# Second layer of a hybrid decoder: attention steps fed into an output projection that runs token tile by token tile

## The chip, the cores and the metric

The kernel runs on the 8 NeuronCores of one Trainium2 chip. Each core computes its own part of the batch and writes its own outputs; no core waits for another. The metric is the device time of the slowest core in microseconds. The profile shows one execution on one core, the slowest of that execution (core 5).

## The reference

The program is one inference step of a two-layer decoder trunk: 4 prompts of 2048 tokens, 32 sample sequences of 8 new tokens each, width 2048. What matters here is the second layer:

```python
q, k, v, qm = attn_project(hp, attn_w_in[j])              # 1536 q, 256 k, 256 v, 512 qm columns
a = swa_prompt(q, k, v, attn_sinks[j])                    # 24 heads of 64, window 128, one sink per head
op = jnp.concatenate([a, cross_attention(qm, mk, mv)], axis=-1) @ attn_w_out[j]
...
q, k, v, qm = attn_project(hs, attn_w_in[j])              # the sample group
kk = jnp.concatenate([cache_win_k[j], k], axis=1)         # 128 cached keys + 8 new ones
vv = jnp.concatenate([cache_win_v[j], v], axis=1)
a = band_attention(q, kk, vv, attn_sinks[j], valid)
os_ = jnp.concatenate([a, cross_attention(qm, cache_mem_k[i], cache_mem_v[i])], axis=-1) @ attn_w_out[j]
xp = xp + op
xs = xs + os_
```

`cross_attention` has 4 heads of 128 over 256 memory tokens. After it comes a SwiGLU feed-forward block of width 5632, and at the end of the trunk a last norm.

## The kernel before

A core has half a prompt (1024 tokens) and 4 sample sequences (32 tokens), with a halo in front. Activations lie transposed, features on the 128 partitions and tokens in the free dimension: `xT` holds the residual stream in float32, `mixT` in bfloat16 what a projection reads or writes (chunks 0 to 11 are the window heads, 12 to 15 the cross-attention heads). The whole program is one list of items, written out in program order; `Prog` (L24) follows every buffer and puts the waits in. Each engine runs its own instructions strictly in that order.

**Weights** come in blocks of 256 columns (1 MB in bfloat16) by DMAs that POOL issues (`win`, L425) into four slots. A load is issued up to four items ahead, and it waits until the matmuls of the item that last used its slot are done. All DMAs that POOL issues stand in one queue, `q0`.

**Layer 1** (L804) goes in four stages:

1. The input projection in three token tiles `T1` of 512, 512 and 160 columns (`proj_tile`, L810): a norm, then 10 weight blocks. `mm16` (L369) is 16 matmuls into one PSUM bank.
2. Attention. One unit is one head of one block of 128 prompt tokens, or one head of one sample sequence. A unit has 8 parts, s0 to s7 (L454 to L517): scores on TensorE, maximum on VectorE, exp on ScalarE, normalization on VectorE, transposition on TensorE, copy on ScalarE, P times V on TensorE, copy on VectorE. `attn_steps` (L519) pipelines them: step t runs s7 of unit t-7, s6 of unit t-6 and so on to s0 of unit t, so a step is the work of one unit, and n units take n + 7 steps.
3. The output projection `out_proj` (L623): 8 weight blocks; each is used for the three token tiles `T1m` of 512, 512 and 32 columns before the next one. VectorE adds the result into `xT` (L634).
4. The feed-forward block.

Stages 1 and 2 overlap through a feed: `start_feed(steps, every)` (L357) hands out one attention step after every so many matmuls of `mm16` (`tick`, L351), and `flush_feed` runs what is left. Steps 0 to 71 (blocks 0 to 2) go into the second projection tile at one per 5 matmuls, steps 72 to 167 (blocks 3 to 6) into the third at one per 4. Steps 168 to 294 (block 7 and the 96 units of the sample sequences) and the 55 steps of the cross-attention (`xattn`, L597: 32 prompt units, then 16 sample units) are run with nothing between them, and then the output projection.

Before the first of the four heads of a sample sequence, `prep` (L607) fetches that sequence's cached memory keys and values with two POOL DMAs (`cmk`, `cmv`, 256 KB each) into one shared buffer `cmkst` and four value buffers. Eight transposes on TensorE and four copies turn the keys round.

While a feed is on, PSUM's eight banks are split (`set_pools`): 5, 6, 7 for projections and for `prep`, 0, 1, 2 for scores, 3 and 4 for transposes and P times V. The first layer feeds its cross-attention into its projection tiles in the same way and calls the same `xattn` and `prep`.

Of the kernel before, what the change touches and what calls it, by code (L numbers as in the profile page):

```python
# [194 lines left out]
def build():  # L195
# [98 lines left out]
    POOLS = {"G": list(range(8)), "S": list(range(8)), "PT": list(range(8)), "O": list(range(8)), "KV": [3, 4, 5, 6, 7]}  # L294
    bk = {"G": 0, "S": 0, "PT": 0, "O": 0, "KV": 0}
# [6 lines left out]
    def bank(pool="G"):  # L302
        if pool != "KV" and POOLS[pool] == POOLS["G"]:
# [9 lines left out]
    def item(comp, ld=None):  # L313
        items.append((ld, comp))
# [282 lines left out]
    def xattn(l, blocks):  # L597
        units = []
# [5 lines left out]
        for s in range(4):  # L604
# [32 lines left out]
    def cache_prep(_):  # L637
# [3 lines left out]
        for s in range(4):  # L641
# [10 lines left out]
            DMA("sp", [(owvs_d[s, 0:120, :], cwv[s, 8:128, :])], [], ["owvs%d" % s], "owvs%d" % s)  # L652

# [150 lines left out]
    def layer1():  # L804
# [90 lines left out]
        tiles = [collect(lambda ti=ti, a=a, b=b: proj_tile(ti, a, b)) for ti, (a, b) in enumerate(T1)]  # L895
        units = []
        for i in range(8):
            c0 = C_MAIN + 128 * i
            for g in range(4):
                for hh in (0, 2, 4, 1, 3, 5):  # L900
# [4 lines left out]
                    units.append(attn_unit(128, mixT.ap[p0:p1, c, c0:c0 + 128], mixT.r(c, (c0, c0 + 128)), KT.ap[p0:p1, g, i * 128:(i + 2) * 128],  # L905
                                           KT.r(g, (i * 128, (i + 2) * 128)), 256, maskb[:, 1 if i == 0 else 0, :], h, vch,
                                           mixT.ap[p0:p1, c, c0:c0 + 128], mixT.r(c, (c0, c0 + 128)), p0, p1))
        for s in range(4):
            c0 = C_SAMP + 8 * s
            for g in range(4):  # L910
                for hh in (0, 2, 4, 1, 3, 5):
                    h = 6 * g + hh
                    c, par = h // 2, h % 2
                    p0, p1 = par * 64, par * 64 + 64
                    vch = [(sVc.ap[:, s, g * 128:(g + 1) * 128], sVc.r(s), 0, 128), (sVn.ap[:8, s, g * 128:(g + 1) * 128], sVn.r(s), 128, 8)]
                    units.append(attn_unit(8, mixT.ap[p0:p1, c, c0:c0 + 8], mixT.r(c, (c0, c0 + 8)), sKT.ap[p0:p1, s, g, :], sKT.r(s, g), 136,
# [10 lines left out]
        for c in steps[168:]:  # L927
            item(c)
# [138 lines left out]
```

How the kernel before makes its waits and increments, by code:

```python
        def run(eng_name, eh):  # L87
            waited = {}
            for o in ops:
                if o["eng"] != eng_name:
                    continue
                need = {}
                for j in o["deps"]:
                    p = ops[j]
                    key = ("d", p["dma"]) if p["dma"] is not None else ("e", p["eng"])
                    if p["sv"] > need.get(key, 0):
                        need[key] = p["sv"]
                for key, v in need.items():
                    if waited.get(key, 0) >= v:
                        continue
                    waited[key] = v
                    sem = dsem[key[1]] if key[0] == "d" else esem[key[1]]
                    eh.wait_ge(sem, v)
                if o["fn"] is None:
                    continue
                ins = o["fn"](eh)
                if o["dma"] is not None:
                    if not isinstance(ins, (list, tuple)):
                        ins = [ins]
                    assert len(ins) == o["ndma"], (len(ins), o["ndma"])
                    for x in ins:
                        x.then_inc(dsem[o["dma"]], 16)
                elif o["sig"]:
                    ins.then_inc(esem[eng_name], 1)
```

## Time and profile before

| What | us |
|---|---|
| two timed runs | 3896.22 and 4035.02 |
| their median | 3965.62 |
| the profiled execution, its own time | 3896.51 |
| its span on the slowest core | 3894.9 |
| spans of the other cores | 3861.2 to 3890.4 |
| TensorE busy | 3423.5 (88%) |
| VectorE busy | 1467.8 (38%) |
| ScalarE busy | 704.3 (18%) |

A span runs from the core's first instruction to its last; 1.6 us of the execution's time lie around it. Busy shares are averages over stages with very different limits, so the stage that the change touches has to be read by itself: the stretches by time, the order of instructions on an engine in a short window, and the waits in brackets behind a row. PE stands for TensorE, PEld for its weight loads, DVE for VectorE, ACT for ScalarE, POOL for GpSimd. Spans of matmuls overlap in these rows; what one costs in a stream is the distance from one start to the next.

### The profile page before, as it was taken

The numbers are of one execution on the slowest core, as the hardware profiler recorded it, in microseconds if no ns is written. First come the engines' busy times: TensorE is split into PE (matmuls) and PEld (weight loads), VectorE is DVE, ScalarE is ACT, GpSimd is POOL, SyncE is SP. The second block draws the span as 40 slices with busy tenths as digits, with TensorE's granted clock in tenths as the row PEclk, the third lists the DMA queues.
The fourth block names the chain that finished last, engine by engine and source line by source line (L and its number), as shares of the span: only waits on it lengthen the run. The fifth ranks groups of instructions, "written<-read, shape, count | busy, mean of one in ns | idle before, by whom it ended". The sixth has DMA issues, their size and how long they took to land.

```text
span 3894.9 us, 61298 instructions; the slowest of 8 cores (3861.2 to 3894.9 us)
## 1 busy us (share of the span) xinstructions
PE 3423.5 (88%) x21228; PEld 1778.2 (46%) x21228; DVE 1467.8 (38%) x3563; ACT 704.3 (18%) x2085; POOL 452.5 (12%) x538
## 2 busy tenths in 40 slices
PE   4679885497999999699998898988899999999995
PEld 3424334343555555355554355554344444444442
DVE  1222323224333333033334467874333333333334
ACT  1111212112000000000001356672200000000003
POOL 0012222200011111111100000000101111111100
PEclk8779896788999999899998898757899999999996
DMA  8679999944466656555655762603546666566632
GB/s 148 135 76 129 106 125 115 126 65 46 55 66 66 66 66 65 54 66 66 66 66 72 88 91 37 83 2 50 55 55 71 72 75 76 66 76 73 69 44 89
DMA packets 716034, 293.63 MB, mean 75 GB/s; under 512 B 523844, under 2 KB 690180, under 8 KB 712982
## 3 DMA queue, kind: packets, MB, share of 16 engines
q0 software_dynamic: 708896, 263.22, 62.3%
q1 hardware_dynamic: 6840, 26.50, 2.1%
q8 instruction: 180, 2.95, 0.3%
q14 instruction: 118, 0.97, 0.1%
HBM read 541.74 MB, written 12.12 MB: 142 GB/s over the span
## 4 chain that ended last, share of the span: by engine, by line
PE 78%; DMA 10%; DVE 5%; ACT 3%; issue 3%; POOL 1%; ACTq 0%; SPq 0%; DVEq 0%; POOLq 0%
PE bank L317 76%; DMA sb_slot<-conv_w_in 6%; PE bank L320 2%; ACT sb_rb L323 2%; DMA sb_ra<-xe 2%; DVE sb_ra L332 2%; DMA sb_rb<-cmk 1%; DVE sb_rb L420 1%; ACT sb_ptr L323 1%; DVE sb_rb L332 1%; DMA sb_ra<-mem 1%; DVE sb_st L475 0%; DVE sb_ra L347 0%; DMA sb_rc<-cwk 0%; POOL sb_slot L341 0%
## 5 line engine op out<-in xcount | busy, mean ns | idle before, releaser
L317 PE MATMUL bank<-sb_ra,sb_slot 128*128 128x512 bf16 (+2 forms) x9984 | 1609.6, 321 | 18.3 <-DVE sb_ra L332 18.2
L317 PE MATMUL bank<-sb_rb,sb_slot 128*128 128x512 bf16 (+4 forms) x7136 | 1243.3, 332 | 117.8 <-DMA sb_slot<-conv_w_in 97.4
L317 PEld LDWEIGHTS bank<-sb_ra,sb_slot 128*128 128x128 bf16 x9984 | 805.1, 97 | 820.5 <-issue 32.5
L317 PEld LDWEIGHTS bank<-sb_rb,sb_slot 128*128 128x128 bf16 x7136 | 617.9, 100 | 695.6 <-issue 168.9
L326 DVE TENSOR_TENSOR sb_rx<-sb_rx,bank 128x512 f32<-128x512 f32 (+2 forms) x1152 | 616.5, 544 | 352.9 <-PE bank L317 310.4
L326 DVE TENSOR_TENSOR sb_rb<-sb_rc,bank 128x512 bf16<-128x512 f32 (+2 forms) x264 | 143.7, 544 | 1205.3 <-PE bank L317 1205.3
L323 ACT ACTIVATE sb_rc<-bank 128x512 f32<-128x512 f32 (+7 forms) x363 | 169.4, 468 | 2180.6 <-PE bank L317 2044.5
L341 POOL DMA_DIRECT2D sb_slot<-w_gate x88 | 100.7, 1144 | 1179.6 <-PE bank L317 1179.6
L320 PE MATMUL bank<-sb_ident,sb_ra 128*128 128x128 f32 (+3 forms) x380 | 81.4, 386 | 111.0 <-DMA sb_ra<-xe 69.1
L317 PE MATMUL bank<-sb_rb,sb_onesb 128*128 128x512 bf16 (+4 forms) x272 | 110.8, 423 | 75.6 <-ACT sb_rb L323 70.1
L323 ACT ACTIVATE sb_rb<-sb_rx 128x512 bf16<-128x512 f32 (+3 forms) x240 | 115.5, 514 | 328.2 <-PE bank L317 288.5
L323 ACT ACTIVATE sb_er<-bank,sb_st 128x257 bf16<-128x257 f32 (+3 forms) x388 | 172.0, 443 | 3.6 <-DVE sb_st L484 1.7
L323 ACT ACTIVATE sb_ptr<-bank 128x256 bf16<-128x256 bf16 (+2 forms) x484 | 138.7, 286 | 178.7 <-DVE sb_st L484 57.1
L475 DVE TENSOR_REDUCE sb_st<-bank 128x1 f32<-128x257 f32 (+3 forms) x388 | 152.2, 393 | 5.8 <-PE bank L317 1.2
L317 PE MATMUL bank<-sb_ptr,sb_rc 128*128 128x128 bf16 (+1 forms) x712 | 107.7, 225 | 37.3 <-ACT sb_ptr L323 33.6
L341 POOL DMA_DIRECT2D sb_slot<-conv_w_in x96 | 109.6, 1145 | 200.9 <-PE bank L317 172.9
L329 DVE TENSOR_SCALAR sb_pr<-sb_er,sb_st 128x256 bf16<-128x256 bf16 (+2 forms) x388 | 115.8, 299 | 42.7 <-DVE sb_st L484 1.4
L320 PEld LDWEIGHTS bank<-sb_ident,sb_ra 128*128 128x128 f32 (+3 forms) x380 | 67.7, 205 | 123.9 <-issue 122.6
L320 PE MATMUL bank<-sb_identb,sb_pr 128*128 128x128 bf16 (+2 forms) x776 | 113.6, 220 | 3.7 <-DVE sb_pr L329 1.2
L341 POOL DMA_DIRECT2D sb_slot<-w_down x44 | 32.8, 746 | 710.9 <-PE bank L317 710.9
L317 PE MATMUL bank<-sb_rc,sb_ra 64*128 64x256 bf16 (+2 forms) x356 | 105.6, 298 | 6.3 <-ACT sb_er L323 3.1
L347 DVE CAST sb_ra<-bank 64x128 bf16<-64x128 f32 (+3 forms) x388 | 93.8, 242 | 35.5 <-PE bank L320 19.8
(74 smaller groups left out, 1413.7 us busy)
## 6 DMA issues: line engine op xcount, KB each, us to landing
sb_slot<-w_gate POOLq DMA_DIRECT2D x88, 512.0 KB, 8.4
sb_slot<-w_up POOLq DMA_DIRECT2D x88, 512.0 KB, 10.4
sb_slot<-w_down POOLq DMA_DIRECT2D x44, 1024.0 KB, 8.3
sb_slot<-conv_w_in POOLq DMA_DIRECT2D x72, 512.0 KB, 17.3
sb_slot<-attn_w_in POOLq DMA_DIRECT2D x30, 1024.0 KB, 9.4
sb_slot<-conv_w_in POOLq DMA_DIRECT2D x24, 1024.0 KB, 21.4
sb_ra<-xe SPq DMA_DIRECT2D x9, 1024.0 KB
sb_slot<-w_mem_kv POOLq DMA_DIRECT2D x8, 1024.0 KB, 21.4
```

The source lines that it names most:

```text
L317: P.op("pe", lambda e: e.matmul(out, lhsT=lhsT, rhs=rhs, start=start, stop=stop), r=r, w=w)
L320: P.op("pe", lambda e: e.transpose(out=out, in_=in_, identity=idn), r=r, w=w)
L323: P.op("act", lambda e: e.activation(out=out, in_=in_, func=func, **kw), r=r, w=w)
L326: P.op(eng, lambda e: e.tensor_tensor(out=out, in0=in0, in1=in1, op=op), r=r, w=w)
L329: P.op(eng, lambda e: e.tensor_scalar(out=out, in0=in0, scalar1=s1, scalar2=None, op0=op0), r=r, w=w)
L332: P.op("dve", lambda e: e.scalar_tensor_tensor(out=out, in0=in0, scalar=scalar, in1=in1, op0=op0, op1=op1), r=r, w=w)
L341: P.op(eng, lambda e: [e.dma_start(out=o, in_=i) for o, i in pairs], r=r, w=w, dma=key, ndma=len(pairs))
L347: P.op(eng, lambda e: e.tensor_copy(out=out, in_=in_), r=r, w=w)
L420: P.op("dve", lambda e: e.reciprocal(out=rr.ap[:, :n], in_=rr.ap[:, :n]), r=rr.r(), w=rr.r())
L475: P.op("dve", lambda e: e.tensor_reduce(out=stt[:nq, 1:2], in_=sin, axis=AX.X, op=ALU.max, negate=True), r=sres_in, w=sres)
```

## The change

The output projection of layer 1 becomes three passes, one per token tile (`out_proj_tile`): each pass loads all 8 weight blocks, so there are 24 loads in place of 8. The matmuls and additions are the same ones in another order. The attention steps that ran by themselves are put elsewhere:

- The list of units is reordered: blocks 0 to 6, the cross-attention of prompt blocks 0 to 3, block 7, the cross-attention of blocks 4 to 7, the window units of the samples, the cross-attention of the samples. It is one pipeline of 336 units and 343 steps.
- Steps 72 to 190 (119 in place of 96) go into the third projection tile, one per 3 matmuls in place of 4.
- Steps 191 to 230 (40) go into the first pass of the output projection, one per 6 matmuls of 512 columns.
- Steps 231 to 342 (112) go into its second pass, one per 2 matmuls.
- The third pass (32 columns) has no feed.
- `prep` takes its PSUM bank from a new pool `X` that holds bank 7 alone, in both layers; layer 1's projections keep banks 5 and 6 while a feed is on.

```diff
-    POOLS = {"G": list(range(8)), "S": list(range(8)), "PT": list(range(8)), "O": list(range(8)), "KV": [3, 4, 5, 6, 7]}
+    POOLS = {"G": list(range(8)), "S": list(range(8)), "PT": list(range(8)), "O": list(range(8)), "KV": [3, 4, 5, 6, 7], "X": [7]}
...
-    def xattn(l, blocks):
+    def xattn(l, blocks, with_sample=True):
...
-                    bt, br = bank()
+                    bt, br = bank("X")
...
+    def out_proj_tile(W, a, b):
+        for db in range(8):
+            def comp(s, db=db):
+                Ws = s_in[s]
+                for dd in range(2):
+                    d = 2 * db + dd
+                    bt, br = bank()
+                    mm16(bt[:, :b - a], br, lambda kc: Ws.ap[:, kc, dd * 128:(dd + 1) * 128], lambda kc: mixT.ap[:, kc, a:b],
+                         lambda kc: Ws.r() + mixT.r(kc, (a, b)))
+                    TT("dve", xT.ap[:, d, a:b], xT.ap[:, d, a:b], bt[:, :b - a], ALU.add, xT.r(d, (a, b)) + [br], xT.r(d, (a, b)))
+            item(comp, win(W, db * 256))
...
+        for i in range(7):
+            units += swa_block(i)
+        units += xattn(1, [(C_MAIN + 128 * i, 128) for i in range(4)], False)
+        units += swa_block(7)
+        units += xattn(1, [(C_MAIN + 128 * i, 128) for i in range(4, 8)], False)
+        units += swa_sample()
+        units += xattn(1, [], True)
         steps = attn_steps(units)
         items.extend(tiles[0])
-        set_pools([5, 6, 7], [0, 1, 2], [3, 4], [3, 4])
+        set_pools([5, 6], [0, 1, 2], [3, 4], [3, 4])
         start_feed(steps[0:72], 5)
         items.extend(tiles[1])
         flush_feed()
-        start_feed(steps[72:168], 4)
+        start_feed(steps[72:191], 3)
         items.extend(tiles[2])
         flush_feed()
-        for c in steps[168:]:
-            item(c)
-        set_pools([5, 6, 7], [0, 1, 2], [3, 4], [3, 4])
-        attn_run(xattn(1, [(C_MAIN + 128 * i, 128) for i in range(8)]))
+        start_feed(steps[191:231], 6)
+        out_proj_tile(awout, *T1m[0])
+        flush_feed()
+        start_feed(steps[231:], 2)
+        out_proj_tile(awout, *T1m[1])
+        flush_feed()
         set_pools(list(range(8)), list(range(8)), list(range(8)), list(range(8)))
-        out_proj(awout, T1m)
+        out_proj_tile(awout, *T1m[2])
         ffn(1, T1m)
```

How instructions move is seen at three places. First TensorE, at the window units of the sample sequences. In the kernel before, a step is P times V (`sb_ptr`), two transposes (`sb_pr`), scores, mask and sink, and the next step stands right behind it:

```order
L317 MATMUL bank3<-sb_ptr0,sb_rc 128x8 x2
L320 MATMUL bank3<-sb_identb,sb_pr0 128x8
L320 MATMUL bank3<-sb_identb,sb_pr0 8x8
L317 MATMUL bank2<-sb_rc,sb_ra 8x136
L317 MATMUL bank2<-sb_maskb,sb_identb 8x136
L317 MATMUL bank2<-sb_snk,sb_identb 8x1 x2
L317 MATMUL bank4<-sb_ptr1,sb_rc 128x8 x2
L320 MATMUL bank4<-sb_identb,sb_pr1 128x8
```

In the changed kernel the same steps stand in the second pass of the output projection, with two of its matmuls (`sb_ra,sb_slot`) between one step and the next:

```order
L317 MATMUL bank5<-sb_ra,sb_slot2 128x512 x2
L317 MATMUL bank4<-sb_ptr1,sb_rc 128x8 x2
L320 MATMUL bank4<-sb_identb,sb_pr1 128x8
L320 MATMUL bank4<-sb_identb,sb_pr1 8x8
L317 MATMUL bank0<-sb_rc,sb_ra 8x136
L317 MATMUL bank0<-sb_maskb,sb_identb 8x136
L317 MATMUL bank0<-sb_snk,sb_identb 8x1 x2
L317 MATMUL bank5<-sb_ra,sb_slot2 128x512 x2
L317 MATMUL bank3<-sb_ptr0,sb_rc 128x8 x2
```

No row of the step itself has changed; the 512-column matmuls are what stood behind all attention before.

Second POOL's queue of DMAs at the end of layer 1's attention. In the kernel before, all four fetches of cached memory stand together behind the first four weight loads:

```order
L341 DMA sb_slot2<-attn_w_out 128x16x256
L341 DMA sb_slot3<-attn_w_out 128x16x256
L341 DMA sb_rb<-cmk 128x2x512
L341 DMA sb_rb<-cmv 128x2x512
L341 DMA sb_rb<-cmk 128x2x512
L341 DMA sb_rb<-cmv 128x2x512
L341 DMA sb_rb<-cmk 128x2x512
L341 DMA sb_rb<-cmv 128x2x512
L341 DMA sb_rb<-cmk 128x2x512
L341 DMA sb_rb<-cmv 128x2x512
L341 DMA sb_slot0<-attn_w_out 128x16x256
```

In the changed kernel 17 weight loads stand ahead of the first fetch, one between the second and the third, and six behind the last, of which the first stands here:

```order
L341 DMA sb_slot0<-attn_w_out 128x16x256
L341 DMA sb_rb<-cmk 128x2x512
L341 DMA sb_rb<-cmv 128x2x512
L341 DMA sb_rb<-cmk 128x2x512
L341 DMA sb_rb<-cmv 128x2x512
L341 DMA sb_slot1<-attn_w_out 128x16x256
L341 DMA sb_rb<-cmk 128x2x512
L341 DMA sb_rb<-cmv 128x2x512
L341 DMA sb_rb<-cmk 128x2x512
L341 DMA sb_rb<-cmv 128x2x512
L341 DMA sb_slot2<-attn_w_out 128x16x256
```

The load into slot 1 waits for the end of the item that used that slot, and the third fetch stands behind it.

Third TensorE at a `prep` of the first layer. Before, its eight transposes (`sb_identb,sb_rb`) go round banks 6, 7 and 5:

```order
L320 MATMUL bank3<-sb_identb,sb_pr0 128x128 x2
L320 MATMUL bank6<-sb_identb,sb_rb 128x128 x2
L320 MATMUL bank7<-sb_identb,sb_rb 128x128 x2
L320 MATMUL bank5<-sb_identb,sb_rb 128x128 x2
L320 MATMUL bank6<-sb_identb,sb_rb 128x128 x2
L317 MATMUL bank0<-sb_rb,sb_ra 8x256
L317 MATMUL bank4<-sb_ptr1,sb_rc 128x128 x2
```

Now all eight write bank 7, so each pair waits for the copy of the pair ahead of it:

```order
L320 MATMUL bank3<-sb_identb,sb_pr0 128x128 x2
L320 MATMUL bank7<-sb_identb,sb_rb 128x128 x8
L317 MATMUL bank0<-sb_rb,sb_ra 8x256
L317 MATMUL bank4<-sb_ptr1,sb_rc 128x128 x2
L320 MATMUL bank4<-sb_identb,sb_pr1 128x128 x2
```

Only the bank has moved; the order of the transposes and copies is the one before.

## Rows read from the trace of the kernel before

**Rows 1.** Page: header, busy time of each engine, the chain that ended last.
```profile
span 3894.9 us, 61298 instructions; the slowest of 8 cores (3861.2 to 3894.9 us)
...
PE 3423.5 (88%) x21228; PEld 1778.2 (46%) x21228; DVE 1467.8 (38%) x3563; ACT 704.3 (18%) x2085; POOL 452.5 (12%) x538
...
PE 78%; DMA 10%; DVE 5%; ACT 3%; issue 3%; POOL 1%; ACTq 0%; SPq 0%; DVEq 0%; POOLq 0%
```
**Rows 2.** Layer 1 by stretches: stretch, length, busy time (instructions) of each engine, granted clock.
```profile
core 5: us, PE busy (x) PEld busy (x) DVE busy (x) ACT busy (x) POOL busy (x), PEclk, DMA share, GB/s
...
2415.80:2476.10 60.30, 54.83 (x577) 35.78 (x577) 51.76 (x195) 40.92 (x149) 6.85 (x6) 1.00 0.81 107
...
2481.00:2510.00 29.00, 27.67 (x198) 16.01 (x195) 24.83 (x95) 20.38 (x73) 2.54 (x3) 0.59 0.96 120
2510.00:2606.50 96.50, 82.59 (x771) 56.49 (x771) 75.16 (x389) 67.61 (x383) 0.00 (x0) 0.50 0.01 2
2606.50:2642.30 35.80, 25.96 (x159) 13.93 (x159) 29.14 (x126) 25.87 (x98) 0.00 (x0) 0.50 0.01 1
2642.30:2669.60 27.30, 17.71 (x130) 9.66 (x129) 17.62 (x84) 15.99 (x66) 4.21 (x6) 0.50 0.42 60
2669.60:2790.00 120.40, 119.69 (x773) 56.65 (x773) 25.13 (x49) 2.06 (x4) 11.64 (x11) 0.98 0.57 62
```
**Rows 3.** TensorE in time order, second projection tile: start, length, operation, count.
```profile
2290.20 1.24 PE L317 MATMUL bank<-sb_rb,sb_slot 128*128 128x512 bf16 x5
2291.28 0.28 PE L317 MATMUL bank<-sb_ptr,sb_rc 128*128 128x128 bf16 x2
...
2291.98 1.24 PE L317 MATMUL bank<-sb_rb,sb_slot 128*128 128x512 bf16 x5
```
**Rows 4.** TensorE in time order, third projection tile: start, key heads, end.
```profile
2339.43 1.15 PE L317 MATMUL bank<-sb_slot,sb_rb 128*128 128x256 bf16 x4 [3.68 <-DVE sb_rb L332]
...
2384.37 0.23 PE L317 MATMUL bank<-sb_rc,sb_swp 64*128 64x128 bf16 x1
...
2388.09 1.03 PE L317 MATMUL bank<-sb_slot,sb_rb 128*128 128x256 bf16 x4
...
2476.48 4.59 PE L317 MATMUL bank<-sb_rb,sb_slot 128*128 128x160 bf16 x64
```
**Rows 5.** TensorE in time order: scores of three successive sample window units.
```profile
2602.79 0.27 PE L317 MATMUL bank<-sb_rc,sb_ra 64*8 64x136 bf16 x1
...
2603.64 0.27 PE L317 MATMUL bank<-sb_rc,sb_ra 64*8 64x136 bf16 x1
...
2604.66 0.27 PE L317 MATMUL bank<-sb_rc,sb_ra 64*8 64x136 bf16 x1
```
**Rows 6.** TensorE in time order: start of the output projection, and the norm behind it.
```profile
2669.72 2.72 PE L317 MATMUL bank<-sb_ra,sb_slot 128*128 128x512 bf16 x6
...
2788.67 0.59 PE L317 MATMUL bank<-sb_rb,sb_onesb 128*128 128x512 bf16 x2
```
**Rows 7.** Page, DMA issues: one weight block, KB, median us from issue to landing.
```profile
sb_slot<-attn_w_in POOLq DMA_DIRECT2D x30, 1024.0 KB, 9.4
```
**Rows 8.** One stretch in which weight loads stand in a row (columns of rows 2).
```profile
2480.00:2505.00 25.00, 23.67 (x179) 14.31 (x177) 21.31 (x82) 16.84 (x61) 3.09 (x4) 0.62 1.17 146
```
**Rows 9.** Cached memory keys, both layers: 8 fetches, issue to landing.
```profile
DMA to landing us min/median/max: 3.9/4.1/25.7
```
**Rows 10.** TensorE in time order: transposes of `prep`, first of layer 0, last of layer 1.
```profile
773.25 0.80 PE L320 MATMUL bank<-sb_identb,sb_rb 128*128 128x128 bf16 x6 [18.73 <-DMA sb_rb<-cmk]
...
2661.21 0.80 PE L320 MATMUL bank<-sb_identb,sb_rb 128*128 128x128 bf16 x6 [1.91 <-DMA sb_rb<-cmk]
2662.20 0.37 PE L320 MATMUL bank<-sb_identb,sb_rb 128*128 128x128 bf16 x2 [0.20 <-ACT sb_rb L323]
```
**Rows 11.** Page: VectorE adding a projection's result into the residual stream.
```profile
L326 DVE TENSOR_TENSOR sb_rx<-sb_rx,bank 128x512 f32<-128x512 f32 (+2 forms) x1152 | 616.5, 544 | 352.9 <-PE bank L317 310.4
```

More of the change, by code:

```diff
@@ L302, in bank @@
     def bank(pool="G"):
-        if pool != "KV" and POOLS[pool] == POOLS["G"]:
+        if pool not in ("KV", "X") and POOLS[pool] == POOLS["G"]:
             pool = "G"
@@ L603, in xattn @@
                                        mixT.ap[:, 12 + h, c0:c0 + nq], mixT.r(12 + h, (c0, c0 + nq)), 0, 128, xsets=True))
-        for s in range(4):
+        for s in (range(4) if with_sample else []):
             b = s
@@ L894, in proj_tile, with swa_block @@
                 item(compq, win(awin, cb * 256 if cb < 6 else 2048 + (cb - 6) * 256))
-        tiles = [collect(lambda ti=ti, a=a, b=b: proj_tile(ti, a, b)) for ti, (a, b) in enumerate(T1)]
-        units = []
-        for i in range(8):
+        def swa_block(i):
+            us = []
             c0 = C_MAIN + 128 * i
@@ L908, in layer1 @@
[L908 to L916, printed above, removed]
-                                           maskb[:8, 0, 0:136], h, vch, mixT.ap[p0:p1, c, c0:c0 + 8], mixT.r(c, (c0, c0 + 8)), p0, p1))
+                    us.append(attn_unit(128, mixT.ap[p0:p1, c, c0:c0 + 128], mixT.r(c, (c0, c0 + 128)), KT.ap[p0:p1, g, i * 128:(i + 2) * 128],
+                                        KT.r(g, (i * 128, (i + 2) * 128)), 256, maskb[:, 1 if i == 0 else 0, :], h, vch,
+                                        mixT.ap[p0:p1, c, c0:c0 + 128], mixT.r(c, (c0, c0 + 128)), p0, p1))
@@ new lines, in swa_block, with swa_sample @@
+            return us
+        def swa_sample():
+            us = []
+            for s in range(4):
+                c0 = C_SAMP + 8 * s
+                for g in range(4):
+                    for hh in (0, 2, 4, 1, 3, 5):
+                        h = 6 * g + hh
+                        c, par = h // 2, h % 2
+                        p0, p1 = par * 64, par * 64 + 64
+                        vch = [(sVc.ap[:, s, g * 128:(g + 1) * 128], sVc.r(s), 0, 128), (sVn.ap[:8, s, g * 128:(g + 1) * 128], sVn.r(s), 128, 8)]
+                        us.append(attn_unit(8, mixT.ap[p0:p1, c, c0:c0 + 8], mixT.r(c, (c0, c0 + 8)), sKT.ap[p0:p1, s, g, :], sKT.r(s, g), 136,
+                                            maskb[:8, 0, 0:136], h, vch, mixT.ap[p0:p1, c, c0:c0 + 8], mixT.r(c, (c0, c0 + 8)), p0, p1))
+            return us
@@ L918, in layer1 @@
+        tiles = [collect(lambda ti=ti, a=a, b=b: proj_tile(ti, a, b)) for ti, (a, b) in enumerate(T1)]
+        units = []
+        for i in range(7):
[5 more added lines that the diff above has]
+        units += xattn(1, [], True)
         steps = attn_steps(units)
         items.extend(tiles[0])
-        set_pools([5, 6, 7], [0, 1, 2], [3, 4], [3, 4])
+        set_pools([5, 6], [0, 1, 2], [3, 4], [3, 4])
```

5 lines of the change are left out of this document (1 added, 4 removed).

## The prediction

> **What bounds the kernel now.** I read the header and the chain first, to see which engine ends the run: TensorE is busy 88% of the span and carries 78% of the chain [rows 1]. So only what shortens TensorE's own sequence counts. Next I cut layer 1 into stretches, because the change touches nothing else except one PSUM bank in layer 0. From 2481.0 to 2669.7 us attention runs by itself, 188.7 us: 29.0 us for what is left of the third tile's feed (24 window units), 96.5 us for the 96 sample units, 35.8 us for 32 prompt cross-attention units, 27.3 us for the 16 sample ones [rows 2]. No engine is full there (TensorE 83 of 96.5 us, VectorE 75, ScalarE 68 in the second), so a step is a round trip between three engines. The granted clock is 0.50, the lower level of 1.2 GHz, for nearly all of it. Behind it stands the output projection, 2669.7 to 2788.7 us, 119.0 us [rows 6], at clock 0.98 with VectorE busy 25 of 120 us [rows 2]: dense matmuls there, idle helpers here. The change lays one over the other. The reader should see in rows 2 that the two stages need different engines, and that their sum is 307.7 us.
>
> **What the change costs and gives, part by part.** Prices on TensorE first. Five matmuls of 512 columns take 2290.20 to 2291.28, 0.216 us each at the full clock; a window step between them takes the rest of the period of 1.78 us, 0.70 us [rows 3]. A cross-attention step has 768 of a window step's 1026 columns: an estimate of 0.52 us. A sample step is 0.85 and 1.02 us from scores to scores at half clock, 1.0 us in the mean (96.5 / 96) [rows 2, 5]. At full clock its TensorE part lies between 0.5 us (scaled down from 0.85 nearly as the clock) and 0.85 us.
>
> *Third projection tile.* It runs from 2339.4 to 2481.1 us, 141.6 us [rows 4]. Now 119 steps instead of 96. With four matmuls between steps a step took 1.256 us (60.3 us for 48 [rows 2]); one 160-column matmul costs 4.59/64 = 0.072 us [rows 4], so 1.18 us with three. That is 140 us, plus some 7 us until the feed is under way, the 3.7 us stall at the swapped key heads (2384.4 to 2388.1 [rows 4]) plus 1 us, and, since 357 of the tile's 448 projection matmuls carry the steps, 91 matmuls with none, 6.5 us: 158.5 us. Against 141.6 this is +17 us. Bounds: +8, if the helpers keep up and a step costs 1.1 us, and +35, if it stays at 1.3 us.
>
> *First pass, 512 columns, 40 steps.* 240 matmuls x 0.216 = 51.8; 17 window steps x 0.70 = 11.9; 16 cross steps x 0.52 = 8.4; 7 sample steps x 0.5 = 3.5; 16 matmuls without a step 3.5. Sum 79 us, bounds 76 and 82. Eight blocks in 79 us is 9.9 us each, while a block takes 1.05 MB at 146 GB/s [rows 8], 7.2 us: the loads stay hidden, the first four being fetched during the projection.
>
> *Second pass, 512 columns, 112 steps.* 89 sample window steps: two matmuls 0.43 us plus the step's own TensorE part, 0.93 to 1.28 us. The round trip needs 1.0 us by rows 2 whatever TensorE does, and VectorE's 16 additions of 0.54 us [rows 11] spread over 112 steps add 0.08, so I take 1.1 us: 98 us, bounds 83 and 114. The sample cross-attention took 27.3 us with its drain [rows 2]; I keep that, for the 46 matmuls between its steps fit into its waits for cached keys. One bank in place of three: in the last `prep` the pair that came back to a used bank started 0.99 us after the first [rows 10], and now three such turns stand in a row where one stood, +1.9 us x 4 = 7.6. Cached keys now queue behind weight loads on the same queue. In layer 0 that happened: TensorE waited 18.73 us [rows 10] for the fetch that landed 25.7 us after issue, against 4.1 in the median [rows 9], behind four loads. Here one load (9.4 us to landing [rows 7]) stands ahead of the first and of the third fetch. The first is issued some 10 us before it is needed, so 2 us are left. The third is needed 1 us after the load ahead of it is issued, so 10 us are lost. Finally 32 matmuls without a step, 7 us. Sum 152 us; bounds 125 (nothing lost at the fetches, 0.95 us a step) and 170.
>
> The clock in this pass decides most. With four 160-column matmuls between steps the granted clock stayed 1.00, with none it fell to 0.50 [rows 2]; here two of 512 columns stand between steps, which is nearer to the fed row than to the bare one, so I take 1.00. The Trainium skill (TensorE: Matmul & The Clock Gate, Part 4: PE-mode transpose) says that transposes do not count as work for the clock gate in the way that other matmuls do, which speaks against filling with attention. The fed tile held 1.00 with two transposes in every step, so the row doesn't bear it out; by the row the sum stays, by the rule it would be that of the second rival.
>
> *Third pass, 32 columns.* Before, 32-column matmuls cost (119.0 - 512 x 0.216) / 256 = 0.033 us, 8.4 us in all, and rode on blocks that were there. Now eight blocks are fetched for 8.4 us of work. Three have been fetched or are on the way when the pass starts; the fourth waits for the last item of the second pass, the other four for slots that come free within some 10 us. So five land in a row: 9.4 + 4 x 7.2 + 1 = 39 us, bounds 33 and 45. Nothing covers this: TensorE's next work, the norm, stands behind it.
>
> *Elsewhere.* Layer 0's four `prep` also lose 1.9 us each, 7.6 us (bounds 0 and 8), since TensorE is what waits there. Two banks in place of three for the projections cost some 2 us where short matmuls follow each other (0 to 3). The feed-forward's first blocks land behind the third pass, under three norms.
>
> **Sum.** Removed: 188.7 + 119.0 = 307.7. Added: 17 + 79 + 152 + 39 + 7.6 + 2 = 296.6. Net -11 us on the profiled execution's 3896.5: **3885 us**, -0.3%. That execution lies 0.3 us above the lower of the two timed runs; the median of the two, 3965.6, holds one run of 4035.0, and I forecast for executions like the profiled one. All terms at their low ends give 3896.5 - 307.7 + 8 + 76 + 125 + 33 = 3831; at their high ends + 35 + 82 + 170 + 45 + 8 + 3 = 3932. So the large gain, 189 us of bare attention, goes mainly into three places: the same attention is still paid on TensorE (some 100 us in the two passes and 17 in the projection), its round trip is still longer than the matmuls between two steps, and 16 more blocks are loaded, five of them uncovered.
>
> **The rivals.** *First: the round trip is hidden too.* If a step costs only TensorE's time, the third tile takes 1.1 us a step (+8), the second pass 0.93 us a step and its fetches fit (125), the third pass 33 us: 3885 - 9 - 27 - 6 = 3843. For it: no engine is full in the bare stretch, and three helpers have more time per step. Against it: at 0.70 us of TensorE work plus 0.29 of matmuls the third tile still took 1.256. The Trainium skill (Perfetto Trace Analysis, Optimization Strategy) holds that stages with different busiest engines gain by being interleaved; no run here has yet shown it with steps this dense. Chance 0.2.
>
> *Second, the other side: the clock falls in the second pass.* Then two matmuls cost 2.72/6 = 0.45 us each [rows 6] and the step 0.85, 1.75 us in place of 1.1: 89 x 0.65 = +58, 3943 us, slower than before by 1.2%. It decides from 1.1 + 11/89 = 1.22 us a step upward. For it: bare attention, window units included, ran at 0.59 and 0.50. Against it: the fed stretch at 1.00. Chance 0.15.
>
> *Third: the transfers cost more.* Every cached fetch, not one, stands behind a load (+20), and the third pass takes 45 us: 3911. For it: 25.7 us in rows 9. Against it: loads are some 19 us apart in the second pass (152 / 8). Chance 0.1.
>
> That the change doesn't do what it says is excluded by the order of instructions.
>
> **How the numbers follow.** Forecast 0.55 (3860 to 3910 by itself), rivals 0.2, 0.15 and 0.1. The range takes in both bounds and the second rival: 3835 to 3945. A change of over 2% (78 us), about what a measurement of this kernel tells from none, would need more than all low ends together (chance 0.03), or the fallen clock with most high ends (0.04); within 2%: 0.93.
>
> **What would show it.** In the profile after: no stretch of attention alone; the third projection tile near 158 us, passes near 79, 152 and 39 us; granted clock near 1.00 in the first two; in the third pass TensorE idle most of the time, released by loads of the output weights; one wait near 10 us for the third fetch of cached keys. I am wrong if the second pass takes under 120 us or over 175 us, if the third takes under 20 us, or if the time leaves the range.

## The result, and the profile after

The changed kernel takes 3913 to 3968 us in seven executions, beside 3886 to 3897 us for the kernel before: a ratio of 1.0137 [1.0093, 1.0181], slower by 1.4%. On the 3890 us of before that is 53 us more, where I had forecast 11 us less; the upper end of my range, 3945 us, lies in the middle of what was measured. (In some executions of every kernel one die or both run all stages at a lower granted clock; all times and ratios below leave those out, and of the kernel with one matmul per step, whose profile is such a one, only the second pass is read.) The profiled execution took 3945.83 us. Its page, the lines that answer to [rows 1]:

```profile
span 3944.3 us, 61247 instructions; the slowest of 8 cores (3877.0 to 3944.3 us)
...
PE 3450.6 (87%) x21228; PEld 1769.8 (45%) x21228; DVE 1470.7 (37%) x3563; ACT 704.8 (18%) x2085; POOL 470.7 (12%) x554
...
PE 79%; DMA 11%; DVE 4%; ACT 2%; issue 2%; POOL 1%; SPq 0%; ACTq 0%; DVEq 0%; POOLq 0%
...
L317 PE MATMUL bank<-sb_ra,sb_slot 128*128 128x512 bf16 (+2 forms) x9984 | 1683.4, 327 | 68.3 <-DMA sb_slot<-attn_w_out 48.9
...
sb_slot<-attn_w_out POOLq DMA_DIRECT2D x24, 1024.0 KB, 11.8
```

Averages tell little here, but TensorE now idles 48.9 us for blocks of the output weights, which take 11.8 us to land (median; the input weights took 9.4, [rows 7]). Of the 48.9 us, 5.06 lie ahead of the first pass and the rest in the third (core 7):

```profile
2502.53 2.72 PE L317 MATMUL bank<-sb_ra,sb_slot 128*128 128x512 bf16 x6 [5.06 <-DMA sb_slot<-attn_w_out]
```

The spans of the cores say more: six lie between 3877.0 and 3908.5 us, two stand out, at a lower mean clock:

```profile
core 0: 3891.8 us, clock 0.909
...
core 6: 3926.0 us, clock 0.887
core 7: 3944.3 us, clock 0.888
```

So I cut the changed stretch on a core of either kind. Rows are third projection tile, first pass, second pass, third pass (columns as in [rows 2]), of core 0 and then of core 7:

```profile
2335.20:2504.00 168.80, 146.36 (x1360) 90.44 (x1360) 133.77 (x512) 109.87 (x392) 10.27 (x9) 0.94 0.35 48
2505.20:2583.30 78.10, 77.36 (x524) 41.29 (x532) 49.28 (x172) 32.22 (x121) 8.46 (x8) 1.00 1.07 132
2583.30:2741.30 158.00, 134.79 (x1073) 72.41 (x1094) 97.22 (x459) 78.14 (x428) 14.75 (x17) 0.85 0.50 67
2741.30:2787.30 46.00, 7.67 (x257) 7.22 (x258) 3.08 (x16) 0.00 (x0) 12.50 (x11) 0.58 1.28 145
...
2325.90:2497.50 171.60, 150.86 (x1360) 94.16 (x1360) 134.17 (x512) 110.05 (x392) 10.27 (x9) 0.89 0.33 45
2502.50:2583.40 80.90, 80.81 (x535) 42.13 (x535) 49.39 (x172) 32.14 (x119) 8.02 (x8) 0.97 1.02 125
2583.40:2786.50 203.10, 186.24 (x1095) 84.61 (x1094) 99.38 (x459) 78.67 (x428) 14.70 (x16) 0.53 0.38 51
2786.50:2838.60 52.10, 7.74 (x257) 7.30 (x258) 2.92 (x16) 0.00 (x0) 12.12 (x11) 0.55 1.29 141
```

| Stage, us | forecast | core 0 | core 7 | all eight |
|---|---|---|---|---|
| third projection tile (before 141.6) | 158.5 | 168.8 | 171.6 | 168.8 to 182.3 |
| wait ahead of the first pass | 0 | 1.2 | 5.1 | 1.2 to 5.1 |
| first pass | 79 | 78.1 | 80.9 | 78 to 81 |
| second pass | 152 | 158.0 | 203.1 | 155.5 to 158.6 on six, 203 on two |
| third pass | 39 | 46.0 | 52.1 | 42 to 55 |

The reader should see two things. On every core the third tile and the third pass are longer than forecast (the 182.3 us are core 6, whose clock stood at 0.50 for the first 61 us of the tile). And one stage, the second pass, differs by 45 us between cores that run the same instructions, with the granted clock 0.85 in one and 0.53 in the other. Its window steps show that directly. TensorE in time order, the two 512-column matmuls between successive steps, first core 0 and then core 7:

```profile
2640.05 0.61 PE L317 MATMUL bank<-sb_ra,sb_slot 128*128 128x512 bf16 x2
...
2641.14 0.60 PE L317 MATMUL bank<-sb_ra,sb_slot 128*128 128x512 bf16 x2
...
2642.24 0.61 PE L317 MATMUL bank<-sb_ra,sb_slot 128*128 128x512 bf16 x2
...
2640.28 1.03 PE L317 MATMUL bank<-sb_ra,sb_slot 128*128 128x512 bf16 x2
...
2641.91 1.03 PE L317 MATMUL bank<-sb_ra,sb_slot 128*128 128x512 bf16 x2
...
2643.55 1.03 PE L317 MATMUL bank<-sb_ra,sb_slot 128*128 128x512 bf16 x2
```

A step takes 1.09 us on core 0 and 1.64 us on core 7. On the six cores, too, the clock of the whole pass is below the 1.00 that I took, at 0.85 to 0.88: from about 100 us into the pass it stood at 0.50 for 37 to 48 us, where the cached keys are turned and waited for. Ten-microsecond stretches of core 7 show when its clock fell, at the start of the second pass, and that TensorE was hardly idle there (9.92 of 10.00 us busy in the stretch of the fall):

```profile
2570.00:2580.00 10.00, 10.00 (x72) 5.23 (x70) 5.28 (x22) 3.87 (x19) 1.14 (x1) 1.00 0.89 110
2580.00:2590.00 10.00, 9.92 (x65) 4.86 (x64) 5.16 (x25) 3.94 (x23) 1.14 (x1) 0.82 1.17 145
2590.00:2600.00 10.00, 10.00 (x62) 4.56 (x60) 5.04 (x25) 3.94 (x24) 0.00 (x0) 0.50 0.25 34
```

In the third pass of core 7 TensorE waits for each block's weights, six times in a row (on core 0 five times):

```profile
2787.01 1.76 PE L317 MATMUL bank<-sb_ra,sb_slot 128*128 128x32 bf16 x64 [1.05 <-DVE sb_rx L326]
2795.07 1.01 PE L317 MATMUL bank<-sb_ra,sb_slot 128*128 128x32 bf16 x32 [6.30 <-DMA sb_slot<-attn_w_out]
2803.02 1.01 PE L317 MATMUL bank<-sb_ra,sb_slot 128*128 128x32 bf16 x32 [6.93 <-DMA sb_slot<-attn_w_out]
...
2837.70 1.01 PE L317 MATMUL bank<-sb_ra,sb_slot 128*128 128x32 bf16 x32 [9.95 <-DMA sb_slot<-attn_w_out]
```

On core 7 the third fetch of cached keys costs 9.06 us, and a turn of the one bank 0.62 us where a used bank took 0.20 in [rows 10]; both are near the forecast:

```profile
2755.78 0.37 PE L320 MATMUL bank<-sb_identb,sb_rb 128*128 128x128 bf16 x2 [9.06 <-DMA sb_rb<-cmk]
2756.78 0.37 PE L320 MATMUL bank<-sb_identb,sb_rb 128*128 128x128 bf16 x2 [0.62 <-ACT sb_rb L323]
```

### The profile page after: what moved, and what is told of

Read it like the earlier page. It is cut to its first block, busy times and chain, and to the rows that moved or that the text cites. A ratio compares the mean times of both kernels' runs of the same rounds, so it can differ in the third digit from the quotient of the medians.

```text
span 3944.3 us, 61247 instructions; the slowest of 8 cores (3877.0 to 3944.3 us)
## 1 busy us (share of the span) xinstructions
PE 3450.6 (87%) x21228; PEld 1769.8 (45%) x21228; DVE 1470.7 (37%) x3563; ACT 704.8 (18%) x2085; POOL 470.7 (12%) x554
## 4 chain that ended last, share of the span: by engine, by line
PE 79%; DMA 11%; DVE 4%; ACT 2%; issue 2%; POOL 1%; SPq 0%; ACTq 0%; DVEq 0%; POOLq 0%
PE bank L317 77%; DMA sb_slot<-conv_w_in 5%; PE bank L320 3%; ACT sb_rb L323 2%; DVE sb_ra L332 2%; DMA sb_slot<-attn_w_out 2%; DMA sb_ra<-xe 1%; DMA sb_rb<-cmk 1%; DVE sb_rb L420 1%; DVE sb_rb L332 1%; DMA sb_ra<-mem 1%; POOL sb_slot L341 0%; DMA sb_rc<-cwk 0%; DMA y<-sb_rb 0%; DVE sb_rb L347 0%
## 5 line engine op out<-in xcount | busy, mean ns | idle before, releaser
L317 PE MATMUL bank<-sb_ra,sb_slot 128*128 128x512 bf16 (+2 forms) x9984 | 1683.4, 327 | 68.3 <-DMA sb_slot<-attn_w_out 48.9
L317 PEld LDWEIGHTS bank<-sb_ra,sb_slot 128*128 128x128 bf16 x9984 | 796.9, 97 | 843.4 <-issue 88.2
L317 PEld LDWEIGHTS bank<-sb_ptr,sb_rc 128*128 128x128 bf16 x712 | 68.6, 108 | 132.0 <-issue 107.4
## 6 DMA issues: line engine op xcount, KB each, us to landing
sb_slot<-attn_w_out POOLq DMA_DIRECT2D x24, 1024.0 KB, 11.8
```

Source lines behind the costliest of these rows:

```text
L317: P.op("pe", lambda e: e.matmul(out, lhsT=lhsT, rhs=rhs, start=start, stop=stop), r=r, w=w)
```

## The experiments

Two theories. **A**: the clock that falls in the second pass on some cores makes the loss. **B**: what no clock explains makes it: the uncovered third pass, the longer third tile, `prep` on one bank. Ratios are to the kernel before.

### One bank for `prep`, alone

The kernel before with this alone:

```diff
-                    bt, br = bank()
+                    bt, br = bank("X")
```

> The kernel before with one part of the change alone: prep takes bank 7 for all its eight transposes, in both layers. Theory A (the clock in the second pass decides) and theory B (many small uncovered pieces make the loss) both need this part to be small: eight preps at 1.9 us each, 15 us if TensorE is what waits at each of them, 8 us if only the first layer's four count; so 3898 to 3912 us beside 3890 to 3897 for the kernel before, a ratio of 1.002 to 1.004. If a single bank holds the pipeline up for longer than its turns (scores behind the transposes wait, then everything behind them), it would be 1.007 or more, and theory B gains.

Measured: 3908.8 and 3922.9 us, beside 3882 to 3900 us of before on the same chip (too few for an interval); the second is more than I expected. In the first, which was profiled, from the norm of the third tile to the output projection it is 346 to 349 us on all cores where it was 338 to 341; in layer 0, from the norm of its third tile to that of its feed-forward block, 349.5 us in the mean of eight cores where it was 343.6. So 7 and 6 us: each prep costs 1.5 to 1.8 of its 1.9 us, in both layers, and this execution shows no further loss (in layer 0 the cores of before differ by 15 us, so the 6 us are rough). Why the other took 14 us more is open.

### `prep` in one go

```diff
-for h in range(4):
-    bt, br = bank("X")
+bt, br = bank("X")
+for h in range(4):
...
-        TRN(b2[:, mt * 128:(mt + 1) * 128], ...)
+        TRN(b2[:, (2 * h + mt) * 128:(2 * h + mt + 1) * 128], ...)
-    cp("dve" if h % 2 else "act", smk[b].ap[:, h, :], ...)
+for h in range(0, 4, 2):
+    cp("dve" if h else "act", smk[b].ap[:, h:h + 2, :], ...)
```

> The changed kernel, but prep writes its eight transposes side by side into the whole of bank 7 and copies them out in two halves afterwards, so that no transpose waits for a copy. If the turns of the one bank cost what the trace shows (0.62, 0.54 and 0.62 us in each of eight preps), the kernel gets 10 to 15 us shorter, a ratio to the changed kernel near 0.997; the second pass's clock is untouched, so by theory A some cores still show 0.50 there and steps of 1.64 us, and the slowest core still lies some 40 us above the fastest. If the waits were hidden, nothing changes.

Measured: 1.0108 [1.0061, 1.0155]. That would be 0.997 of the changed kernel, as expected, but the two intervals overlap, and the stages have to show it: the layer-0 stretch falls to 340.5 us, from 349.8 in the changed kernel, and the second pass to 147 to 151 us on the five cores that hold the clock. On the three others the second pass was 178 to 197 us.

### The feed spread evenly

```diff
-start_feed(steps[191:231], 6)
+start_feed(steps[191:276], 3)
...
-start_feed(steps[231:], 2)
+start_feed(steps[276:], 3)
```

> The changed kernel with the 152 remaining attention steps spread evenly over the first two passes: 85 steps in the first pass and 67 in the second, both one per 3 matmuls of 512 columns. Theory A: with three matmuls between steps the granted clock stays at 1.00 on all eight cores in both passes, a sample step costs about 1.2 us, the two passes take 105 to 110 and 115 to 120 us, and the slowest core is 40 to 60 us shorter than in the changed kernel: 3885 to 3905 us, with the cores' spans close together again. Theory B (the clock is a side show; third pass, third projection tile and prep make the loss): only the 10 us that a better balance of the two passes gives, 3900 to 3935 us where the cores held the clock before. A third possibility, that sample steps themselves pull the clock down whatever stands between them: 0.50 in both passes on some cores, and 3950 us or more.

Measured: 1.0104 [1.0071, 1.0137]. From 2610 to 2640 us, in the sample window steps, the granted clock is 1.00 on all eight cores, and the spans close up to 3889 to 3923 us (on cores 0 and 7 the third tile took 182 us at a clock near 0.80, as on core 6 of the changed kernel). Of the slowest core (5), the matmuls between two steps:

```profile
2600.67 0.82 PE L317 MATMUL bank<-sb_ra,sb_slot 128*128 128x512 bf16 x3
...
2601.98 0.82 PE L317 MATMUL bank<-sb_ra,sb_slot 128*128 128x512 bf16 x3
```

A step is 1.31 us. That is core 0's step in the changed kernel (1.09) plus one matmul (0.216). There TensorE was busy for 29.05 of 30 us (core 0 of the changed kernel):

```profile
2610.00:2640.00 30.00, 29.05 (x271) 17.02 (x275) 23.41 (x115) 19.33 (x112) 2.29 (x2) 1.00 0.36 47
```

So at the full clock TensorE itself is the bound in these steps, and spreading them buys nothing but the clock. The passes took 115 to 118 and 130 to 133 us, more than expected, partly because the fetches of cached keys now cost 8.4 and 7.6 us (on core 1). So theory A has its mechanism but not the whole loss: with no clock lost in the sample window steps, it is still 1% slower than before.

### No third pass

```diff
-out_proj_tile(awout, *T1m[2])
```

> The changed kernel without the third pass: the output projection of the 32 sample columns and its eight weight loads are left out. Its trace shows 42 to 55 us per core. If that is its price, the kernel gets 40 to 50 us shorter (near 3870 to 3900 us beside 3913 to 3968). If it is given back behind, because the feed-forward block's first weights then come no earlier than the norms end, or the norm has to wait, it is 25 to 35 us. Theory A expects the spread between cores and the 0.50 in the second pass to stay; theory B expects this run to account for most of the loss against the kernel before.

Measured: 1.0073 [1.0043, 1.0104]. The four cores that held the clock span 3837 to 3861 us, where such cores took 3877 to 3908 us: 44 us in the mean, the full price. But on the other four the second pass was 200 to 204 us, and their spans, 3891 to 3916 us, set the time.

### The third pass split around two norms

```diff
-out_proj_tile(awout, *T1m[2])
-ffn(1, T1m)
+third = collect(lambda: out_proj_tile(awout, *T1m[2]))
+items.extend(third[:4])
+ffn_norms(1, T1m[:2])
+items.extend(third[4:])
+ffn(1, T1m, nrm=T1m[2:])
```

> The changed kernel with the third pass cut in two: four of its weight blocks, whose loads were issued during the second pass, right behind that pass, then the feed-forward block's norms of the two large token tiles (13 us each in the trace of the changed kernel), then the other four blocks and the small norm. Theory B1 (the third pass costs its full 42 to 55 us because nothing lies beside its loads): the last four loads land under the norms, from the end of the second pass to the feed-forward block's first matmul it is about 60 us in place of 90, and the kernel is 25 to 35 us shorter than the changed one in every core, whatever the clock does. Rival: the loads only move the wait to the feed-forward block's own first weights, which now come behind them; then less than 10 us.

Measured: 1.0116 [1.0038, 1.0195]. From the end of the second pass to the end of the program it is 1129.7 us in the mean of eight cores, 25 us less than the 1154.8 us of the changed kernel: the last four blocks wait for VectorE's norm now and no longer for loads. That is the low end of what I expected. The time hardly shows it, since two cores fell to 0.50 in the second pass (202 and 203 us) and ended last.

### The cached keys early

`prep` is cut into a fetch and a turn, which are hung on steps of the first pass:

```diff
+for s in range(4):
+    with_early(191 + 8 * s, early[s][0])
+    with_early(198 + 8 * s, early[s][1])
```

> The changed kernel with the fetches of cached keys and values and the eight transposes of each sequence taken out of the second pass and given to the steps of the first, each fetch seven steps ahead of its transposes. If fetches that stand behind weight loads cost what the trace shows (9.7 us at the third, 0.6 to 1 us at others) and each turn 3.2 us, the second pass becomes 22 to 26 us shorter and the first 10 to 13 us longer: 10 to 14 us net. The clock in the second pass's window steps stays as it was: still some cores at 0.50, steps of 1.64 us there. If a fetch in the first pass also waits behind a load, the first pass grows by 20 us or more and nothing is gained.

Measured: 1.0133 [1.0094, 1.0171], nothing gained. The second pass fell to 128 or 129 us on the four cores whose clock held, to 141 or 142 us on three whose clock fell for 44 to 48 us, and to 175 us on core 0, whose clock fell for 150; but the first rose from 80 to 102 to 107 us: there the first fetch stands behind four weight loads, and TensorE waited 7.4 us for it and 4.4 us for a weight block (core 3).

### One matmul between steps

```diff
-start_feed(steps[231:], 2)
+start_feed(steps[231:], 1)
```

> The changed kernel with one matmul between steps in the second pass in place of two: its 112 steps go with the first 112 matmuls and 144 matmuls follow with nothing between them. Theory A (the share of 512-column matmuls between the small sample steps decides whether the clock is held: three between steps held it on eight cores of eight, two on five or six): the granted clock is 0.50 during the window steps on all eight cores, a step takes about 1.3 us, and the second pass is near 195 us everywhere, with no spread between cores. Rival (the fall is a matter of the core or the moment and not of what stands between steps): some cores stay at 1.00 with steps of 0.85 to 1.0 us and a second pass near 155 us, others fall, as in the changed kernel.

Measured, the second pass of core 0 and of core 7, and core 0 within the window steps:

```profile
2578.00:2764.30 186.30, 160.10 (x1070) 79.82 (x1091) 98.98 (x458) 78.53 (x428) 14.60 (x17) 0.59 0.43 57
2610.00:2640.00 30.00, 28.66 (x221) 15.30 (x223) 20.41 (x99) 16.76 (x98) 1.14 (x1) 0.50 0.28 37
...
2807.00:2992.70 185.70, 165.83 (x1092) 79.80 (x1091) 98.93 (x459) 79.01 (x428) 14.59 (x16) 0.60 0.43 54
```

On all eight cores, of either die, the pass takes 185.7 to 188.4 us at a mean clock of 0.59 or 0.60. The spread is gone, all have fallen. With the even feed this shows that what stands between the steps matters: with one matmul no core of eight held, with two most did, with three eight of eight did in that run. It doesn't show which cores fall when there are two.

### The third tile at one step per 4

The units of the first four blocks' cross-attention are moved ahead of blocks 4 to 7, so that the first pass can start 23 steps earlier.

```diff
-start_feed(steps[72:191], 3)
+start_feed(steps[72:168], 4)
...
-start_feed(steps[191:231], 6)
+start_feed(steps[168:231], 4)
```

> The changed kernel with the third projection tile fed as before the change: steps 72 to 167, one per 4 matmuls, and the 23 steps that this leaves over go into the first pass (63 steps, one per 4); the units of blocks 4 to 7 stand behind those of the first four blocks' cross-attention, as the first pass needs. If the denser feed made the tile 169 to 182 us, where I had forecast 158.5, it comes back to 142 to 148 us and the first pass grows from 78 to about 95 us: 8 to 15 us shorter in all, and the cores on which the tile's clock dipped (195 us to the first pass in place of 182) are gone. If the two banks in place of three made it slow, it stays above 155 us with 96 steps. The second pass is untouched: some cores at 0.50 and near 203 us.

Measured: 1.0050 [1.0020, 1.0081], better by more than twice what I expected. Third tile, first, second and third pass of core 0, and the second pass of core 1:

```profile
2330.00:2467.30 137.30, 123.34 (x1177) 79.55 (x1178) 110.32 (x420) 89.85 (x323) 10.27 (x9) 0.94 0.45 60
2467.30:2562.40 95.10, 95.00 (x720) 52.16 (x719) 73.96 (x267) 52.52 (x192) 9.33 (x9) 1.00 0.87 109
2562.40:2718.90 156.50, 139.18 (x1094) 72.40 (x1093) 97.77 (x458) 78.08 (x428) 14.84 (x17) 0.86 0.51 67
2718.90:2753.80 34.90, 7.60 (x256) 7.17 (x257) 2.64 (x14) 0.00 (x0) 11.77 (x11) 0.56 1.36 173
...
2553.70:2758.10 204.40, 184.55 (x1093) 84.07 (x1092) 99.11 (x458) 78.94 (x428) 14.76 (x17) 0.54 0.38 51
```

The tile falls by 31.5 us for 23 steps taken out (1.37 us each), and the first pass grows by 17 us for the same steps (0.74 us each). On all eight cores the tile takes 137.3 to 137.5 us: the long tile of core 6 did not occur, and the wait ahead of the first pass is gone. Two banks are not what made the tile slow, for they are still two. Three cores fell in the second pass. The third pass became shorter as well (34.9 us); why was not tried.

### Versions made of these

All four edits (one go, even feed, split, early keys):

> All four edits together: transposes in one go, one step per 3 matmuls in both passes, the split third pass, the early keys. If the pieces add (the first 9 us in layer 0 and some 5 in layer 1, the split 30, the early keys 10 to 14) and the denser matmuls keep the clock at 1.00 on all eight cores as in the evenly fed kernel (3923 us there), it is 3855 to 3880 us, faster than the kernel before by 0.3 to 1%. If the clock falls in it on some cores, 3890 to 3920 us. If the pieces only uncover each other's waits, it stays above the kernel before.

Measured: 0.9965 [0.9939, 0.9992]; 3879 us in the profile, at the upper edge of what I expected, and up to 3903 us in the others. The second pass is 96.6 or 96.7 us at 1.00 on all eight cores. What was left lay in the first pass (135 to 139 us):

```profile
2518.94 1.01 PE L320 MATMUL bank<-sb_identb,sb_rb 128*128 128x128 bf16 x8 [15.07 <-DMA sb_rb<-cmk]
```

Then fetches further ahead, and the first token tile's norm of the feed-forward block as pieces of the second pass's steps:

```diff
-    with_early(191 + 8 * s, early[s][0])
-    with_early(198 + 8 * s, early[s][1])
+for s, (tf, tt) in enumerate(((191, 213), (214, 226), (227, 239), (240, 252))):
...
-ffn_norms(1, T1m[:2])
+ffn_norms(1, T1m[1:2])
```

> The kernel with all four edits, and two more: each fetch of cached keys now stands 12 to 22 steps ahead of its transposes in the first pass (there TensorE waited 15 us for the first, because it lands behind four weight loads), and the feed-forward block's norm of the first token tile goes into the second pass's steps, since that tile's residual is final when the first pass ends. If these waits and the norm (13 us of an almost idle TensorE) were on the path, it is 22 to 28 us shorter, 3850 to 3860 us, and 0.8 to 1.2% faster than the kernel before. If VectorE and ScalarE have no room in the second pass, that pass grows from 97 to 110 us or more and half of it is lost. The granted clock in the second pass stays at 1.00 on all cores.

Measured: 0.9940 [0.9916, 0.9963], 3868 to 3884 us. The 15 us wait went (first pass near 121 us on core 0), but the second pass grew from 97 to 116 us on core 0, and the clock dipped to 0.50 for a while on all eight cores. The miss is the norm: it gave 12 us behind the pass (core 0) and took 19 in it.

With the third tile at one step per 4 (steps 72 to 167), and the passes from 168 and 253, one per 3:

> Both together: the six edits, and the third projection tile at one step per 4 matmuls, so that the two passes carry 175 steps at one per 3. If the pieces add, it is 8 to 15 us shorter than the kernel with six edits: 3838 to 3850 us. If the passes are full (TensorE is busy all the time there, so 23 more steps at 0.7 to 1.0 us cost 16 to 23 us, and the tile gives back 25), nothing is gained.

Measured: 0.9878 [0.9847, 0.9910], 3841 to 3863 us, spans 3816 to 3839 us: faster than before by 1.2%.

And with the norm behind the pass again, `ffn_norms(1, T1m[:2])`:

> The kernel of the run before this one with the first token tile's norm taken out of the second pass again and put back behind it. With the norm in it, that pass took 134 us on core 0 with the granted clock between 0.50 and 1.00; without it, and with 23 steps fewer, it took 97 us at 1.00 on all eight cores. Theory: the norm's work on ScalarE and VectorE, and the narrow matmul steps beside it, are what lengthened the pass, so it is 100 to 115 us here with the clock near 1.00, and the norm costs 10 to 13 us behind it: 8 to 20 us shorter in all, 3825 to 3845 us. Rival: it is the 90 steps, not the norm, that bring the clock down; then the pass stays at 125 us or more and the kernel is 5 to 10 us longer, 3850 to 3865 us.

Measured: 3845.5 and 3846.8 us, beside 3876 to 3896 us of before on that chip (too few for an interval), the upper edge of what I expected. Both passes of core 0 and of core 3:

```profile
2462.60:2583.60 121.00, 113.63 (x910) 62.63 (x926) 91.83 (x357) 70.22 (x284) 14.76 (x17) 1.00 0.79 103
2583.60:2695.60 112.00, 107.53 (x862) 58.49 (x877) 78.59 (x357) 58.58 (x327) 9.19 (x9) 1.00 0.60 77
...
2456.30:2592.70 136.40, 131.11 (x926) 66.72 (x924) 92.25 (x359) 70.27 (x284) 14.78 (x17) 0.84 0.72 91
2592.70:2715.90 123.20, 121.38 (x883) 61.47 (x880) 78.53 (x356) 58.58 (x327) 9.14 (x9) 0.87 0.56 70
```

Seven cores run both passes at 1.00 and span 3814 to 3834 us, so it was mainly the norm, not the 90 steps, that brought the clock down in the version before. The eighth fell for 75 us even at one step per 3, and sets the time. It is no better than the version with the norm in the pass, by the times there are.

## Why the prediction was wrong

**Right:** that the bare attention would not be won back; the first pass (78 to 81 us for 79); the third fetch (9.06 us for 10 on core 7, 9.73 on core 0); `prep` (1.5 to 1.8 us for 1.9); that the wait for weights would fill the third pass. The 1.1 us of a window step in the second pass came out as well (1.09), but by luck: I took a round trip of 1.0 us and the additions, and the trace shows TensorE's own work. Two slips in the working cost little: 2.72/6 = 0.45 us takes in the tail of the last matmul (at half clock two took 0.83 us), and the sum of the low ends, 3831 us, lies below the range.

**The clock of the second pass.** The step that failed most is "so I take 1.00". Two matmuls between steps lie between the fed row and the bare one, I wrote, nearer to the first. The runs show that with two the clock can hold or fall: six cores at 1.00 with 1.09 us per step (forecast 1.1), two at 0.50 with 1.64 us. My second rival had the mechanism and nearly the size (1.75 us, 58 us; measured 45 us between the cores), but I gave it one chance of 0.15 for the kernel. The time is that of the slowest of eight cores. In the six profiles whose second pass has two matmuls between steps (the changed kernel's and five experiments'), 15 of 48 cores fell, for 119 us or more (three others, with the early keys, for 44 to 48 us); at that share, if cores fall independently, all eight hold in 0.69^8 = 5 of 100 executions. One of the seven, 3913 us, shows no core with a mean clock below 0.90. Which cores fall changes from run to run. In 14 of the 15 the clock fell 3.5 to 4.9 us after the second pass began; apart from the other one, at 41 us, and those three, at 75 us, a core that got past that held the clock until its cached keys, about 100 us in. What decides at the start of the pass was not tried.

**The third tile: "so 1.18 us with three".** I took one 160-column matmul off a step of 1.256 us. The row that says no stood in the trace: TensorE had 54.83 us of work in 60.30 us, VectorE 51.76 [rows 2], so the step did not wait for TensorE alone. Window steps of the changed kernel, core 0, the first and the last of nine mask additions:

```profile
2450.91 0.28 PE L317 MATMUL bank<-sb_maskb,sb_identb 128*128 128x256 bf16 x1
...
2460.80 0.28 PE L317 MATMUL bank<-sb_maskb,sb_identb 128*128 128x256 bf16 x1
```

And the load of the engines in that stretch (columns of [rows 2]):

```profile
2450.00:2460.00 10.00, 8.88 (x91) 5.44 (x89) 8.58 (x35) 7.03 (x27) 1.15 (x1) 1.00 0.26 35
```

Eight steps take 9.89 us, 1.24 us each, with three matmuls as with four; VectorE is busy 8.58 of 10 us. At this pace 119 steps cost 7 us more than I counted (0.06 each); the tile took 27 us more than before where I had 17. In the first half of the tile, where the projection's matmuls have 256 columns, the pace was 1.32 us before and is 1.21 now (mask additions of before, core 5, then of the changed kernel, core 0):

```profile
2352.88 0.28 PE L317 MATMUL bank<-sb_maskb,sb_identb 128*128 128x256 bf16 x1
...
2354.19 0.28 PE L317 MATMUL bank<-sb_maskb,sb_identb 128*128 128x256 bf16 x1
...
2352.80 0.28 PE L317 MATMUL bank<-sb_maskb,sb_identb 128*128 128x256 bf16 x1
...
2354.01 0.28 PE L317 MATMUL bank<-sb_maskb,sb_identb 128*128 128x256 bf16 x1
```

My 1.256 us came from the second half alone: the same terms, put to the tile of before, give 135.9 us for its 141.6. And TensorE waits more often for ScalarE's copy of the transposed probabilities (`sb_ptr`), 25 times against 12 in the tile of before (the same cores; us in total, times, longest):

```profile
PE bank L317 <- ACT sb_ptr L323: 5.8, 12, 2.0
...
PE bank L317 <- ACT sb_ptr L323: 11.4, 25, 2.5
```

The run at one per 4 shows the worth of it: a step that costs 1.37 us here costs 0.74 us beside 512-column matmuls, where TensorE is the bound.

**The third pass: "9.4 + 4 x 7.2 + 1".** The landing time came from the input projection's weights; the trace of before had 11.1 us for the output projection's own:

```profile
sb_slot<-attn_w_out POOLq DMA_DIRECT2D x8, 1024.0 KB, 11.1
```

Five or six blocks wait, not 7.2 us apart but 7.4 to 11.0 (core 7): 42 to 55 us, 49 in the mean, 10 more than forecast. And one wait stood at nothing in my sum: "the loads stay hidden" did not hold for the first block of the first pass, for which TensorE waits 1.2 to 5.1 us.

**The sum.** Where no core falls, these two terms and the second pass's 6 us put the changed stretch 10 + 10 + 6 = 26 us over the forecast of -11: +15 us, and with the wait ahead of the first pass +16 to +20. The six cores that held span 3891.8 us in the mean, the eight of before 3874.4: +17; and the execution without a fallen core stood at 3913 us, 23 over before. The fall adds 45 us to the cores it hits; because these are not always the late ones, it makes the other 30 us of the 53, by that one execution. The kernel with the third tile at one step per 4 bears it out: its one execution without a fallen core took 3885 us, 35 less than the mean of the eight others. So, by this estimate, B is a third to nearly half of the loss and A the rest, and neither undone alone (even feed 1.0104, third pass left out 1.0073) reaches the kernel before.

The Trainium skill (TensorE: Matmul & The Clock Gate, HAM oscillation — how this bites in real kernels) tells of a clock that falls when TensorE idles between groups of matmuls. Core 7 fell with TensorE busy 9.92 of 10.00 us, so a reader who looks for idle gaps alone would have missed this. The rule of the Trainium skill (TensorE: Matmul & The Clock Gate, Part 4: PE-mode transpose), that transposes do not count as other matmuls do, was not separated here: the sample steps also hold matmuls of 8 rows, and no run has these without transposes.

My first rival, that overlap pays in full, named the right direction for another layout. The Trainium skill (Perfetto Trace Analysis, Optimization Strategy) holds that interleaving stages with different busiest engines can pay; the last versions agree, with 1.2%, once the clock is held and the loads are covered.

## What to carry to other kernels

Here a step fed between matmuls cost 1.37 us, with its waits for the helpers, beside 160-column matmuls, and 0.74 us, TensorE's share, beside 512-column ones: put it where its own bound is hidden, and do not scale a period by the matmul you take off unless TensorE is busy for all of it. Where the metric is the slowest core, a chance that one core loses its clock has to be taken to the power of the cores, as far as they fall independently. And splitting a loop by tiles reloads its weights; the reload is free only if something stands beside its last loads.

## What was not expected of the hardware

The same instructions ran at either clock level on different cores of one execution, and core 7 did not win the clock back for 191 us, though for 130 of them TensorE was busy 10.00 of every 10 us. Three 512-column matmuls per step are no safe side either: in the last version core 3 shows 0.84 in the first pass where seven cores show 1.00, and in each of the two versions with the norm in the second pass two cores lost the clock for 23 to 38 us in the first.
